# One peeled first step and one loop for the other expert steps, in a mixture-of-experts layer on one core

## The chip, the cores and the metric

The kernel runs on one core of a Trainium2 chip, in one launch. The metric is the device time of a run in microseconds (us). TensorE is called PE, VectorE DVE, ScalarE ACT, GpSimd POOL and SyncE SP. Each engine works through its own program; the programs meet only at counters (semaphores).

## The reference, cut to what matters

One decoder layer is computed for 1024 prompt tokens and 32 sample tokens (1056 rows of 1024 numbers). A mixing part (attention and a short convolution) comes first; then each token is sent to two of 32 experts, and the last rows are normalised. What the change touches is the expert part:

```
hid = silu(t @ w_gate[e]) * (t @ w_up[e])           # 1024 -> 256, twice
out = out + combine[:, e:e + 1] * (hid @ w_down[e]) # 256 -> 1024
```

The reference does this for all tokens and all experts, with a weight `combine` that is zero for 30 of the 32 experts of a token. The kernel gathers, for each expert, only the tokens that chose it.

## The kernel before, in words

The work up to about 800 us (conditioning, projections, convolution, attention, output projection) is the same in both kernels. Then comes the routing stage: DVE works out on the chip which token goes to which expert, and writes a table, `plan`, that every engine reads with register loads. In that stage PE has little to do, and runs blocks of repeated products whose result nobody reads (`keep_running`, line 878 of the profile); they stand in both kernels and are not touched.

**The expert steps.** The chosen tokens are laid out in halves of 64 rows, each half for one expert. A step j takes two halves. The table `plan` gives for each step a code: in which of four weight slots the first half's expert lies, and whether the second half is of the same expert or of the next. There are 27 steps for this input. In a step

- POOL gathers 128 rows of the tokens into `xg` by an indirect DMA (L1825 to L1828), one step ahead;
- PE transposes `xg` (L902, 8 products), and ACT copies the transposes to `xT` (L1195);
- PE multiplies `xT` with the gate and up weights (L934, 32 matmuls); this row of a step is called its gate-up products;
- ACT and DVE make `hid` of it (L1201, L1665, L1667), PE transposes `hid` (L946), ACT copies it to `hidT` (L1206);
- PE multiplies `hidT` with the down weights (L918 and L919, 8 matmuls each), DVE scales the result to `yrow` (L1679), and POOL scatters the rows to memory by an indirect DMA (L1834 to L1837).

PE's order in step j is: gate-up products of j, transposes of the gathered rows of j + 1, down products of j - 1, transposes of `hid` of j. So the down products lie one step behind, and a last set follows after the last step.

**The code of a step.** Which of the four slots holds the weights is known only on the chip, so `in_slots` writes the products eight times, once for each pair of slots, behind a tree of branches; a step runs one of the eight. A step's code on PE is thus long, and how many copies of a step the program holds matters for its size. In the kernel before, `expert_steps` (L345) writes the first two steps out, then a loop (`Fori`, run `mid` = 23 times) for the steps 2 to 24, and then writes the last two steps out. The arguments of a step say whether there is a step before it (`before`: 0 none, 1 the first one, 2 any) and how many steps are left (`left`: 2, 1 or 0): the last step gathers and transposes nothing, the last two start no gather. DVE, ACT and POOL use the same frame for their share of a step.

**What sets the order.** On each engine the order is the written one. SP's queue holds the weight loads: experts 4 to 31 are loaded into the slot of the expert four places earlier, once PE is through with that one's gate-up products (L489, L490, wait on `gu_ps`) or down products (L494, wait on `y_ps`). Three counters pass a step on: `xg_in` (16 for each gather that landed), `y_done` (one for each `yrow`), `y_out` (16 for each scatter that landed). After the steps, SP reads the scattered rows back (L535, after a wait on all of `y_out`), and DVE, ACT and POOL finish nine tiles.

Of the kernel before, what the change touches and what calls it, by code (L numbers as in the profile page):

```python
# [15 lines left out]
ALU = mybir.AluOpType  # L16
# [15 lines left out]
NE = NG * EPG  # L32
# [82 lines left out]
def build(nc, consts, x_prompt, x_sample, cache_k, cache_v, state_conv, page_table, c_prompt, c_sample,  # L115
# [24 lines left out]
    with ExitStack() as ctx:  # L140
# [204 lines left out]
        def expert_steps(eng, step, mid):  # L345

            step(0, 0, 2)
            step(1, 1, 2)
            with eng.Fori(0, mid) as m:
                step(m + 2, 2, 2)  # L350
            step(mid + 2, 2, 1)
            step(mid + 3, 2, 0)
# [32 lines left out]
        def _(sp):  # L385
# [129 lines left out]
            mid = sp.value_load(plan[0:1, MID:MID + 1], min_val=NE // LANES - 4, max_val=MAXS - 4)  # L515
# [12 lines left out]
            sp.wait_ge(W["y_out"], 16 * mid + 64)  # L528
# [30 lines left out]
        def _(pe):  # L559
# [338 lines left out]
            mid = pe.value_load(plan[0:1, MID:MID + 1], min_val=NE // LANES - 4, max_val=MAXS - 4)  # L898
# [6 lines left out]
            def down_products(j, again):  # L905
                code, turn = step_code(pe, j)
                if again:
                    pe.wait_ge(W["y_done"], j)
                pe.wait_ge(W["hidT_sb"], j + 1)

                def products(sa, sb, next_turn):
                    pe.wait_ge(W[f"wdn_in{sa}"], turn >> 1)
                    if sb != sa:
                        pe.wait_ge(W[f"wdn_in{sb}"], (turn >> 1) + 16 * next_turn)
                    for n in range(2):
                        a = slice(512 * n, 512 * n + 512)
                        for c in range(FC):
                            mm(psum[0:LW, 5 + n, :], hidT[:, c, 0:LW], wdn[sa][:, c, a], start=(c == 0), stop=(c == FC - 1))  # L918
                            last = mm(psum[LW:P, 5 + n, :], hidT[:, c, LW:P], wdn[sb][:, c, a], start=(c == 0), stop=(c == FC - 1))  # L919
                    last.then_inc(S["y_ps"], 1)  # L920

                in_slots(pe, code, products)

            def expert_products(j, before, left):
# [14 lines left out]
                if left:  # L939
                    pe.wait_ge(W["xg_in"], 16 * j + 32)  # L940
                    gather_transposes()
                if before:
                    down_products(j - 1, before == 2)
# [9 lines left out]
            down_products(mid + 3, True)  # L953
# [8 lines left out]
        def _(act):  # L962
# [229 lines left out]
            mid = act.value_load(plan[0:1, MID:MID + 1], min_val=NE // LANES - 4, max_val=MAXS - 4)  # L1192
# [4 lines left out]
            def expert_copies(j, before, left):  # L1197
# [4 lines left out]
                if left:  # L1202
                    act.wait_ge(W["xgT_ps"], j + 2)
                    copy_xT()
# [16 lines left out]
        def _(dve):  # L1221
# [397 lines left out]
            link(TS(R["mn"][0:1, 0:1], inc[0:1, NE - 1:NE], float(-3 * LANES - 1), None, ALU.add))  # L1619
# [41 lines left out]
            mid = dve.value_load(plan[0:1, MID:MID + 1], min_val=NE // LANES - 4, max_val=MAXS - 4)  # L1661

            def expert_gates(j, before, left):
# [17 lines left out]
            expert_steps(dve, expert_gates, mid)  # L1681
            weighted_rows(mid + 3, True)
# [23 lines left out]
        def _(pool):  # L1706
# [115 lines left out]
            mid = pool.value_load(plan[0:1, MID:MID + 1], min_val=NE // LANES - 4, max_val=MAXS - 4)  # L1822
# [8 lines left out]
            def scatter_rows(j):  # L1831
                pool.wait_ge(W["y_done"], j + 1)
# [7 lines left out]
            def move_rows(j, before, left):  # L1840

                if left == 2:
                    pool.wait_ge(W["xgT_ps"], j + 2)
                    pool.sem_inc(S["go_on"], 1)
                    gather_rows(j + 2)
                if before:
                    scatter_rows(j - 1)
# [6 lines left out]
            scatter_rows(mid + 3)  # L1854
# [35 lines left out]
```

## Time and profile before

| | |
|---|---|
| three runs | 1265.53, 1269.44, 1269.63 us; median 1269.44 |
| the profiled execution | 1260.67 us, of which the span from the first to the last instruction is 1259.0 |
| mean granted PE clock | 0.924 of full speed |
| busy share of the span | PE 86%, PEld (its weight loads) 54%, DVE 41%, ACT 23%, POOL 15% |
| chain that ended last, by engine | PE 68%, DMA 12%, DVE 8%, "issue" 6%, ACT 4% |
| expert steps | from 853.96 us (first gate-up products) to about 1209 us (last scatter is issued) |

PE is the engine that bounds most of the span, and "issue" is time in which an engine waited for nothing that the profile shows. The program of an engine is itself read from memory in blocks; the profile lists that as an instruction queue: q8 moves packets of 16 KB (0.80 MB in 49 packets over the span).

### The profile page before, as it was taken

The numbers are of one execution on the slowest core, as the hardware profiler recorded it, in microseconds if no ns is written. First come the engines' busy times: TensorE is split into PE (matmuls) and PEld (weight loads), VectorE is DVE, ScalarE is ACT, GpSimd is POOL, SyncE is SP. The second block draws the span as 40 slices with busy tenths as digits, with TensorE's granted clock in tenths as the row PEclk, the third lists the DMA queues.
The fourth block names the chain that finished last, engine by engine and source line by source line (L and its number), as shares of the span: only waits on it lengthen the run. The fifth ranks groups of instructions, "written<-read, shape, count | busy, mean of one in ns | idle before, by whom it ended". The sixth has DMA issues, their size and how long they took to land.

```text
span 1259.0 us, 16296 instructions
## 1 busy us (share of the span) xinstructions
PE 1086.9 (86%) x5645; PEld 682.9 (54%) x5646; DVE 512.1 (41%) x1043; ACT 287.5 (23%) x576; POOL 193.2 (15%) x327
## 2 busy tenths in 40 slices
PE   4789999999996799779897999887999997999920
PEld 0455778899994466555545888453333333333300
DVE  1643353233327877543333544471122221212147
ACT  1422121101104565532323222001111111111112
POOL 1212001100001212003330101001111111122124
PEclk9699999999998999978967999779999998999965
DMA  9998201111102113069855100645749999998146
GB/s 330 306 316 299 54 1 42 46 34 51 45 6 73 36 32 107 1 205 339 293 156 180 51 35 34 281 182 196 261 176 388 375 381 422 387 412 302 47 165 255
DMA packets 69700, 229.85 MB, mean 183 GB/s; under 512 B 12360, under 2 KB 25032, under 8 KB 54266
## 3 DMA queue, kind: packets, MB, share of 16 engines
q1 hardware_dynamic: 53130, 185.35, 39.4%
q0 software_dynamic: 16496, 43.49, 10.3%
q8 instruction: 49, 0.80, 0.3%
q14 instruction: 25, 0.20, 0.1%
HBM read 212.50 MB, written 27.32 MB: 190 GB/s over the span
## 4 chain that ended last, share of the span: by engine, by line
PE 68%; DMA 12%; DVE 8%; issue 6%; ACT 4%; SPq 2%; POOL 1%; POOLq 0%; ACTq 0%; DVEq 0%
PE psum L934 13%; PE psum L567 7%; PE psum L918 6%; DMA wada<-in_w_ada_dram 5%; PE psum L687 4%; PE psum L688 4%; PE psum L689 4%; PE psum L623 3%; PE psum L625 3%; PE psum L624 3%; PE psum L708 3%; DMA wgu<-in_w_up_dram 2%; PE psum L902 2%; PE psum L762 2%; PE psum L717 2%
## 5 line engine op out<-in xcount | busy, mean ns | idle before, releaser
L934 PE MATMUL psum<-wgu,xT 128*64 128x512 f32 x864 | 194.4, 603 | 16.8 <-issue 8.2
L934 PEld LDWEIGHTS psum<-wgu,xT 128*64 128x64 f32 x864 | 61.6, 139 | 129.6 <-issue 126.5
L918 PE MATMUL psum<-wdn,hidT 128*64 128x512 f32 x216 | 98.3, 598 | 6.0 <-issue 5.9
L919 PE MATMUL psum<-wdn,hidT 128*64 128x512 f32 x216 | 98.4, 598 | 0.0
L1665 DVE SCALAR_TENSOR_TENSOR gated<-th,psum 128x256 f32<-128x256 f32 x27 | 11.4, 421 | 208.4 <-ACT th L1201 208.4
L687 PE MATMUL psum<-hTH,wcvH 128*128 128x352 f32 x288 | 93.9, 326 | 2.1 <-DVE wcvL L1282 2.1
L688 PE MATMUL psum<-hTH,wcvL 128*128 128x352 f32 x288 | 93.0, 323 | 0.0
L689 PE MATMUL psum<-hTL,wcvH 128*128 128x352 f32 x288 | 93.0, 323 | 0.0
L623 PE MATMUL psum<-wH,hTH 128*128 128x512 f32 (+1 forms) x216 | 88.5, 410 | 2.4 <-DVE hTL L1271 2.4
L708 PE MATMUL psum<-kT,qz 128*128 128x512 f32 (+3 forms) x192 | 76.7, 512 | 15.2 <-ACT pexp L1071 13.4
L625 PE MATMUL psum<-wH,hTL 128*128 128x512 f32 (+1 forms) x216 | 86.1, 399 | 0.0
L624 PE MATMUL psum<-wL,hTH 128*128 128x512 f32 (+1 forms) x216 | 85.8, 397 | 0.0
L567 PE MATMUL psum<-woutH,mixH 128*128 128x512 f32 (+1 forms) x144 | 59.0, 410 | 8.5 <-DVE mixL L1494 8.5
L1679 DVE TENSOR_TENSOR yrow<-psum,gmul 128x1024 f32<-128x1024 f32 x27 | 33.1, 1224 | 72.2 <-PE psum L919 72.2
L1716 POOL TENSOR_SCALAR small<-small 128x1 f32<-128x1 f32 (+3 forms) x36 | 13.4, 372 | 319.1 <-ACT ajunk L1080 104.0
L1071 ACT ACTIVATE pexp<-psum,small 128x128 f32<-128x128 f32 (+7 forms) x64 | 47.6, 743 | 47.1 <-DVE small L1393 47.0
L708 PEld LDWEIGHTS psum<-kT,qz 128*128 128x128 f32 x192 | 32.6, 197 | 47.4 <-ACT pexp L1071 28.1
L567 PE MATMUL psum<-woutH,mixL 128*128 128x512 f32 (+1 forms) x144 | 57.9, 402 | 0.0
L567 PE MATMUL psum<-woutL,mixH 128*128 128x512 f32 (+1 forms) x144 | 57.9, 402 | 0.0
L918 PEld LDWEIGHTS psum<-wdn,hidT 128*64 128x64 f32 x216 | 27.4, 136 | 55.4 <-issue 53.3
L1201 ACT ACTIVATE th<-psum 128x256 f32<-128x256 f32 x27 | 10.4, 384 | 201.1 <-PE psum L934 201.1
L687 PEld LDWEIGHTS psum<-hTH,wcvH 128*128 128x128 f32 x288 | 54.5, 189 | 2.2 <-DVE wcvL L1282 2.2
(297 smaller groups left out, 1848.1 us busy)
## 6 DMA issues: line engine op xcount, KB each, us to landing
wgu<-in_w_gate_dram SPq DMA_DIRECT2D x32, 1024.0 KB, 10.9
wgu<-in_w_up_dram SPq DMA_DIRECT2D x32, 1024.0 KB, 13.3
wdn<-in_w_down_dram SPq DMA_DIRECT2D x32, 1024.0 KB, 11.4
wada<-in_w_ada_dram SPq DMA_DIRECT2D x24, 1024.0 KB, 8.1
kseq<-in_cache_k_dram SPq DMA_DIRECT2D x64, 256.0 KB, 3.5
vseq<-in_cache_v_dram POOLq DMA_DIRECT2D x64, 256.0 KB, 3.6
yg<-y_scratch SPq DMA_DIRECT2D x16, 512.0 KB, 5.9
wcv<-in_w_in_dram SPq DMA_DIRECT2D x12, 512.0 KB, 3.8
```

The lines of the kernel that those rows point to most:

```text
L567: ins = mm(out, r32(x(c)), r32(w(c)), start=(begin and c == 0 and k == 0), stop=(end and c == chunks - 1 and k == 2))
L623: mm(psum[0:n, 2 + m % 2, :], r32(x), r32(wH[:, c, :]), start=(c == 0), stop=False)
L624: mm(psum[0:n, 2 + m % 2, :], r32(x), r32(wL[blk][:, c, :]), start=False, stop=False)
L625: last = mm(psum[0:n, 2 + m % 2, :], r32(xl), r32(wH[:, c, :]), start=False, stop=(c == DC - 1))
L687: mm(out, r32(wcvH[n % 2][:, c, :]), r32(hTH[:, c, a]), start=(c == 0), stop=False)
L688: mm(out, r32(wcvL[n % 3][:, c, :]), r32(hTH[:, c, a]), start=False, stop=False)
L689: last = mm(out, r32(wcvH[n % 2][:, c, :]), r32(hTL_of(c)[:, a]), start=False, stop=(c == DC - 1))
L708: last = mm(psum[:, 2 * u + a // 512, 0:b - a], qz[i % 2][:, u, h, :], kT[:, h, a:b], start=True, stop=True)
L918: mm(psum[0:LW, 5 + n, :], hidT[:, c, 0:LW], wdn[sa][:, c, a], start=(c == 0), stop=(c == FC - 1))
L919: last = mm(psum[LW:P, 5 + n, :], hidT[:, c, LW:P], wdn[sb][:, c, a], start=(c == 0), stop=(c == FC - 1))
L934: last = mm(psum[lo:lo + LW, 2, :].rearrange("p (g n) -> p g n", g=2), xT[:, c, lo:lo + LW], wgu[s][:, :, c, :], start=(c == 0), stop=(c = ...
L1071: A(pe2[w % 2][:, u, 0:nk], src, ACT.Exp, bias=nm[:, k:k + 1], accum_out=ls[:, k:k + 1]).then_inc(S["exp_done"], 1)
```

## The change

`expert_steps` now writes out one step (step 0) and has one loop, run `mid` times, for all the others; `mid` becomes 26, so there are 27 steps as before. Each step of the loop is the same: it has a step before it, it waits for a gather, transposes and copies the gathered rows, and POOL starts a gather two steps ahead. In the last two steps these gathers (27 and 28) belong to columns of the index table in which no token stands; their products are not used. So that the first down products can hold the same wait as the others, DVE counts `y_done` up by one before its first step, and the waits on `y_done` count one more. DVE still writes out its first two steps; its loop runs `mid` - 1 times.

```diff
         def expert_steps(eng, step, mid):
 
-            step(0, 0, 2)
-            step(1, 1, 2)
+            step(0, False)
             with eng.Fori(0, mid) as m:
-                step(m + 2, 2, 2)
-            step(mid + 2, 2, 1)
-            step(mid + 3, 2, 0)
+                step(m + 1, True)
...
-            def down_products(j, again):
+            def down_products(j):
                 code, turn = step_code(pe, j)
-                if again:
-                    pe.wait_ge(W["y_done"], j)
+                pe.wait_ge(W["y_done"], j + 1)
                 pe.wait_ge(W["hidT_sb"], j + 1)
...
                 in_slots(pe, code, products)
-                if left:
-                    pe.wait_ge(W["xg_in"], 16 * j + 32)
-                    gather_transposes()
+                pe.wait_ge(W["xg_in"], 16 * j + 32)
+                gather_transposes()
                 if before:
-                    down_products(j - 1, before == 2)
+                    down_products(j - 1)
...
-                if left:
-                    act.wait_ge(W["xgT_ps"], j + 2)
-                    copy_xT()
+                act.wait_ge(W["xgT_ps"], j + 2)
+                copy_xT()
...
-            link(TS(R["mn"][0:1, 0:1], inc[0:1, NE - 1:NE], float(-3 * LANES - 1), None, ALU.add))
+            link(TS(R["mn"][0:1, 0:1], inc[0:1, NE - 1:NE], -1.0, None, ALU.add))
...
-            expert_steps(dve, expert_gates, mid)
-            weighted_rows(mid + 3, True)
+            dve.sem_inc(S["y_done"], 1)
+            expert_gates(0, 0)
+            expert_gates(1, 1)
+            with dve.Fori(0, mid - 1) as m:
+                expert_gates(m + 2, 2)
+            weighted_rows(mid, True)
...
-            def move_rows(j, before, left):
-
-                if left == 2:
-                    pool.wait_ge(W["xgT_ps"], j + 2)
-                    pool.sem_inc(S["go_on"], 1)
-                    gather_rows(j + 2)
+            def move_rows(j, before):
+                pool.wait_ge(W["xgT_ps"], j + 2)
+                pool.sem_inc(S["go_on"], 1)
+                gather_rows(j + 2)
                 if before:
                     scatter_rows(j - 1)
```

In PE's program of before, the loop begins behind the second written step; its down products (L918, L919) are followed by the transposes of `hid`, and then by the branch into the loop and the loop's first register load:

```order
L919 MATMUL psum<-wdn_195,hidT 64x512
L369 UNCONDITIONAL_BRANCH
L946 MATMUL psum<-cst,hid 128x128 [waits hid_done]
L946 MATMUL psum<-cst,hid 128x128
L349 UNCONDITIONAL_BRANCH
L349 ISA
L356 TENSOR_LOAD plan
L356 ISA x2
L926 REGISTER_ALU
L367 REGISTER_ALU [waits xT_sb]
```

In the changed program it begins behind step 0, which has gate-up products (now L930) and no down products:

```order
L930 MATMUL psum<-wgu_191,xT 64x512
L366 UNCONDITIONAL_BRANCH
L899 MATMUL psum<-cst,xg 128x128 [waits xg_in]
L899 MATMUL psum<-cst,xg 128x128 x7
L941 MATMUL psum<-cst,hid 128x128 [waits hid_done]
L941 MATMUL psum<-cst,hid 128x128
L348 UNCONDITIONAL_BRANCH
L348 ISA
L353 TENSOR_LOAD plan
L353 ISA x2
L922 REGISTER_ALU
L364 REGISTER_ALU [waits xT_sb]
```

So the entry of the loop moved from between the steps 1 and 2 to between the steps 0 and 1. Over the whole expert part PE's program before holds five copies of the gate-up products and five of the down products (640 and 320 rows), and the changed one two and two (256 and 128 rows).

At the end of PE's last step, before, the register load for the down products follows the gate-up products directly:

```order
L934 MATMUL psum<-wgu_194,xT 64x512
L934 MATMUL psum<-wgu_191,xT 64x512
L369 UNCONDITIONAL_BRANCH
L356 TENSOR_LOAD plan
L356 ISA x2
L367 REGISTER_ALU [waits hidT_sb,y_done]
```

In the changed program the last step is a turn of the loop, with the transposes of a gather in this place:

```order
L930 MATMUL psum<-wgu_191,xT 64x512
L366 UNCONDITIONAL_BRANCH
L935 ISA
L899 MATMUL psum<-cst,xg 128x128 [waits xg_in]
L899 MATMUL psum<-cst,xg 128x128 x7
L353 ISA
L353 TENSOR_LOAD plan
L353 ISA x2
L364 REGISTER_ALU [waits hidT_sb,y_done]
```

Eight products and a wait on `xg_in` came in between.

POOL's program of before has, behind the loop, only scatters (three of them, for the steps 24 to 26):

```order
L349 REGISTER_ALU
L349 COMPARE_AND_BRANCH
L1832 REGISTER_ALU
L1834 ISA [waits y_done]
L1834 COPY sidx<-yidx 128x1
L1837 DMA y_scratch<-yrow,sidx 2112x1024 [waits sidx_done]
```

In the changed program two of these are turns of the loop, each with a gather ahead of its scatter:

```order
L1823 ISA [waits xgT_ps]
L1823 COPY gidx<-xrow 128x1
L1824 REGISTER_ALU
L1826 DMA xg<-h_scratch,gidx 128x1024 [waits gidx_done]
L1830 REGISTER_ALU
L1832 ISA [waits y_done]
L1832 COPY sidx<-yidx 128x1
L1833 REGISTER_ALU
L1835 DMA y_scratch<-yrow,sidx 2112x1024 [waits sidx_done]
```

Two gathers moved in ahead of two scatters on POOL's queue.

## Rows read from the trace of the kernel before

**Rows 1.** The page: DMA queue of PE's program: packets, MB, share of 16 engines.
```profile
q8 instruction: 49, 0.80, 0.3%
```

**Rows 2.** Timeline of PE, steps 0 to 3: start, length, instruction, [idle before <-releaser].
```profile
864.20 7.09 PE L934 MATMUL psum<-wgu,xT 128*64 128x512 f32 x32 [1.26 <-issue]
...
876.05 0.50 PE L946 MATMUL psum<-cst,hid 128*128 128x128 f32 x2
881.16 8.64 PE L934 MATMUL psum<-wgu,xT 128*64 128x512 f32 x32 [4.61 <-issue]
...
894.84 7.09 PE L934 MATMUL psum<-wgu,xT 128*64 128x512 f32 x32
```

**Rows 3.** Timeline of PE, end of step 23 to step 26.
```profile
1162.67 7.09 PE L934 MATMUL psum<-wgu,xT 128*64 128x512 f32 x32
...
1174.36 0.51 PE L946 MATMUL psum<-cst,hid 128*128 128x128 f32 x2
1174.80 7.09 PE L934 MATMUL psum<-wgu,xT 128*64 128x512 f32 x32
1182.91 0.64 PE L918 MATMUL psum<-wdn,hidT 128*64 128x512 f32 x1
...
1186.49 0.51 PE L946 MATMUL psum<-cst,hid 128*128 128x128 f32 x2
1189.33 7.09 PE L934 MATMUL psum<-wgu,xT 128*64 128x512 f32 x32 [2.33 <-issue]
1196.24 0.59 PE L918 MATMUL psum<-wdn,hidT 128*64 128x512 f32 x1
```

**Rows 4.** The chain that ended last: start, length, what.
```profile
863.20 1.00 issue
...
1200.06 1.23 DVE yrow L1679
1201.29 1.44 issue
```

**Rows 5.** Groups of PE from 900 to 1170 us: busy, mean ns | idle before.
```profile
L934 PE MATMUL psum<-wgu,xT 128*64 128x512 f32 x682 | 152.7, 600 | 6.9 <-DMA wgu<-in_w_up_dram 6.9
```

**Rows 6.** Instruction queue, 0 to 850, 850 to 896, 1170 to 1259 us.
```profile
q8 instruction: 32, 0.52, 0.3%
q8 instruction: 9, 0.15, 1.2%
q8 instruction: 8, 0.13, 0.6%
```

**Rows 7.** Instruction queue, 876.5 to 881.2 and 1185.5 to 1189.4 us.
```profile
q8 instruction: 2, 0.03, 2.6%
q8 instruction: 2, 0.03, 2.9%
```

**Rows 8.** Stretches: length, busy by engine, then PEclk, DMA share, GB/s.
```profile
880.00:890.00 10.00, 8.84 (x34) 3.12 (x35) 0.00 (x0) 0.08 (x1) 0.00 (x0) 0.83 0.22 86
920.00:940.00 20.00, 20.00 (x98) 7.50 (x97) 4.18 (x6) 2.42 (x5) 3.66 (x6) 1.00 0.19 69
1186.00:1190.00 4.00, 1.67 (x10) 0.67 (x8) 1.23 (x1) 0.37 (x1) 0.94 (x2) 1.00 0.03 8
```

**Rows 9.** Waits of SP's queue, 840 to 1230 us: total, times, longest.
```profile
SPq L489 <- PE psum L934: 103.0, 10, 28.0
```

**Rows 10.** Instructions on the tile `xg`: the gathers' time from issue to landing.
```profile
DMA to landing us min/median/max: 3.3/6.9/9.5
```

**Rows 11.** Timeline of POOL from 1170 us, of ACT from 1180 us.
```profile
1172.25 1.04 POOL L1828 DMA_INDIRECT xg<-h_scratch,gidx  x1 [0.95 <-POOL gidx L1825]
...
1201.53 0.72 POOL L1834 COPY sidx<-yidx 128x1 int32 x1 [11.29 <-DVE yrow L1679]
...
1183.01 1.01 ACT L1195 COPY xT<-psum 128x1024 f32<-128x1024 f32 x1 [0.61 <-PE psum L902]
1200.32 0.37 ACT L1206 COPY hidT<-psum 128x256 f32<-128x256 f32 x1 [3.48 <-PE psum L946]
```

More of the change, by code:

```diff
@@ L514, in _ @@
                 load_down(e)
-            mid = sp.value_load(plan[0:1, MID:MID + 1], min_val=NE // LANES - 4, max_val=MAXS - 4)
+            mid = sp.value_load(plan[0:1, MID:MID + 1], min_val=NE // LANES - 1, max_val=MAXS - 1)
             for e in range(SLOTS, NE):
@@ L526, in _ @@
             load_down(NE - 1)
-            sp.wait_ge(W["y_out"], 16 * mid + 64)
+            sp.wait_ge(W["y_out"], 16 * mid + 16)
             sp.sem_inc(S["go_on"], 1)
@@ L897, in _ @@
             pe.wait_ge(W["plan_done"], 1)
-            mid = pe.value_load(plan[0:1, MID:MID + 1], min_val=NE // LANES - 4, max_val=MAXS - 4)
+            mid = pe.value_load(plan[0:1, MID:MID + 1], min_val=NE // LANES - 1, max_val=MAXS - 1)
             def gather_transposes():
@@ L922, in down_products, with expert_products @@
                 in_slots(pe, code, products)
-            def expert_products(j, before, left):
+            def expert_products(j, before):
                 code, turn = step_code(pe, j)
@@ L952, in _ @@
             expert_steps(pe, expert_products, mid)
-            down_products(mid + 3, True)
+            down_products(mid)
         def bc(ap, shape, axes):
@@ L1191, in _, with expert_copies @@
             act.wait_ge(W["plan_done"], 1)
-            mid = act.value_load(plan[0:1, MID:MID + 1], min_val=NE // LANES - 4, max_val=MAXS - 4)
+            mid = act.value_load(plan[0:1, MID:MID + 1], min_val=NE // LANES - 1, max_val=MAXS - 1)
             def copy_xT():
                 nc.scalar.copy(xT[:, :, :], psum[:, 0:2, :].rearrange("p b (c n) -> p (b c) n", c=4)).then_inc(S["xT_sb"], 1)
-            def expert_copies(j, before, left):
+            def expert_copies(j, before):
                 act.wait_ge(W["gu_ps"], j + 1)
@@ L1658, in _, with expert_gates @@
             dve.wait_ge(W["rows_in"], 4 * ROWSEMS + 16 * NT + 16)
-            mid = dve.value_load(plan[0:1, MID:MID + 1], min_val=NE // LANES - 4, max_val=MAXS - 4)
-            def expert_gates(j, before, left):
+            mid = dve.value_load(plan[0:1, MID:MID + 1], min_val=NE // LANES - 1, max_val=MAXS - 1)
+            def expert_gates(j, before):
                 dve.wait_ge(W["th_done"], j + 1)
@@ L1821, in _ @@
             pool.wait_ge(W["plan_done"], 2)
-            mid = pool.value_load(plan[0:1, MID:MID + 1], min_val=NE // LANES - 4, max_val=MAXS - 4)
+            mid = pool.value_load(plan[0:1, MID:MID + 1], min_val=NE // LANES - 1, max_val=MAXS - 1)
             def gather_rows(j):
@@ L1831, in scatter_rows @@
             def scatter_rows(j):
-                pool.wait_ge(W["y_done"], j + 1)
+                pool.wait_ge(W["y_done"], j + 2)
                 pool.sem_inc(S["go_on"], 1)
@@ L1853, in _ @@
             expert_steps(pool, move_rows, mid)
-            scatter_rows(mid + 3)
+            scatter_rows(mid)
             for t in range(NT):
```

## The prediction

> **What bounds the kernel now.** The page says that PE bounds most of the span, so I went to the expert steps by PE's timeline, then to the chain that ended last, then to the instruction queue. The reader is to see one thing in the timeline: a step of the loop costs 12.13 us (gate-up products at 1162.67 and again at 1174.80, [rows 3]), and there PE never stops between two steps: the transposes of `hid` at 1174.36 are followed by the next gate-up products 0.44 us later. At two places it does stop. Between step 1 (written out) and step 2 (the loop's first) 876.05 is followed by 881.16, with 4.61 us of "issue" [rows 2]. Between step 25 and step 26 (both written out) 1186.49 is followed by 1189.33, with 2.33 us of "issue" [rows 3]. In the loop from 900 to 1170 us the gate-up products have no such idle time at all; their 6.9 us are waits for weights [rows 5].
>
> What is waited for is the engine's own program. Of 49 packets of the instruction queue [rows 1], 32 land before the expert steps, 9 in the steps 0 to 2 and 8 from 1170 us on [rows 6]; that makes 49, so between 896 and 1170 us, in more than 20 turns of the loop, there is none. And in each of the two gaps there are two packets [rows 7]. I read this so: the first pass through a piece of code may have to wait for it, above all where the branch tree jumps over products that aren't run; a loop that was run once stays loaded.
>
> The first gap has a second price. The gate-up products behind it take 8.64 us instead of 7.09 [rows 2, 3], in a stretch whose mean granted clock is 0.83 [rows 8]: PE stood still for 4.61 us before, and came back at the lower of its two levels, 1.2 of 2.4 GHz, for a part of them. Behind the shorter gap the clock stayed at 1.00 [rows 8].
>
> **The change, part by part.** It takes three of five copies of a step's products out of PE's program. Step 0 stays as it is. Step 1 is now the loop's first turn; its code lies where the code of the written step 1 lay, with the same eight variants, so the packets that it needs come as before, and its gate-up products should start at 864.20 as before [rows 2].
>
> *The turn from step 1 to step 2* is now a jump back to code that step 1 has just run through or past. Before, 876.05 to 881.16 is 5.11 us; a turn of the loop takes 0.44 us; the difference is -4.67 us. What bounds it: 0 if a jump back waits like the entry, -4.67 if it is like all others. I take -4.67, because the turn from step 2 to step 3 in the kernel before was also the loop's first jump back, and it cost nothing: step 3 starts at 894.84 with no idle time [rows 2]. With the gap goes the slow clock: 8.64 to 7.09 is -1.55 us (0 if some gap stays that is long enough to lower the clock).
>
> *The turn from step 25 to step 26* becomes a turn of the loop: 1186.49 to 1189.33 is 2.84 us, less 0.44, which is -2.40 us.
>
> *The last step's transposes* are new work on PE. From gate-up products to down products step 25, with transposes, takes 1182.91 - 1174.80 = 8.11 us, step 26, without, 1196.24 - 1189.33 = 6.91 us [rows 3]: +1.20 us, all of it on the path, since PE has nothing else there. They wait for gather 27, which POOL now starts in step 25. In step 24 POOL's gather was issued at 1172.25 [rows 11]; the slowest of 27 took 9.5 us to land [rows 10], which gives 1181.75, and the gate-up products of the next step end at 1174.80 + 7.09 = 1181.89. So even the slowest is in time, by 0.14 us, and at the end the weights are all loaded. Cover gone, it would cost the part that is late.
>
> *POOL's two gathers* (27 and 28) stand ahead of the scatters of rows 24 and 25. POOL waited 11.29 us for `yrow` before the scatter at 1201.53 [rows 11]; a gather keeps it for its 1.04 us and about 1.2 us of preparation after the transposes, so it is done some 2 us before that `yrow`: 0. Without that cover only the last scatter would count. *ACT's extra copy* of 1.01 us falls where ACT idles 3.48 us before the copy of `hidT` [rows 11]: 0. *The wait on `y_done`* in the first down products is satisfied by DVE's extra count, which is made before `hid` of step 0 exists: 0. DVE's program has the same peeled steps and loop entry as before: 0.
>
> *The last down products* keep their 1.44 us of "issue" behind `yrow` [rows 4]. They are one step's branch tree behind a wait, like the 1.00 us between the copy of `xT` at 863.20 and step 1's gate-up products [rows 4]; their code is still behind the loop, and a first pass. I leave both as they are.
>
> The sum is -4.67 - 1.55 - 2.40 + 1.20 = -7.42 us.
>
> *Is it given back to the weights?* Later, gate-up products wait 6.9 us for weights [rows 5], so a PE that comes earlier could wait longer. But from 920 to 940 us the DMA engines are at 0.19 [rows 8]: everything issued is in, and SP is waiting for PE, up to 28.0 us [rows 9], to free the next slot. What comes after is started by PE's progress, so it moves with it. The 6.22 us of the front are kept and the 6.9 us of waits stay. The reading back at the end starts from the last scatter and moves too.
>
> Here the Trainium skill speaks against the change. Its page "Runtime: NRT & Kernel Launch", section "Instruction fetch mechanics", says that a taken branch whose target isn't in the window of two pages of 16 KiB has to fetch the target before it goes on, and that kernels therefore prefer full unrolling where they can. For a first pass this case's trace agrees (two packets in each gap, 4.61 and 2.33 us). For the loop it doesn't: more than 20 turns without one packet. The same section gives TensorE 128 KiB of instruction memory, which fits that. By the rule for the loop, the changed kernel would pay at every turn; by the rows it pays at none.
>
> **The rivals.** *B, the price belongs to the loop's entry and moves with it.* The branch into the loop now follows step 0 directly. If a loop's entry costs 4.61 us wherever it stands, PE, which would be free at 864.20 - 1.26 = 862.94, starts step 1 at 867.55, +3.35, and the slow clock comes with it, +1.55: the gain is 2.52 us. For it: the larger gap stands just there. Against: the gap at 1187 has no loop near it, and packets too [rows 7]. 1269.44 - 2.52 = 1266.9.
>
> *C, the weights take the front's gain.* Then only -2.40 + 1.20 = -1.20 stays: 1268.2. For it: 6.9 us of waits for weights. Against: the DMA share of 0.19, above.
>
> *D, slower: the new loop doesn't stay loaded.* It begins at another place within the 16 KB blocks. If it took one block more than can be held, each of 25 jumps back would pay a gap of 2.33 to 4.61 us, which is 58 to 115 us: about 1320 to 1377. The change loses from 7.42 / 25 = 0.30 us for a turn on. Against: loop and step are as long as before, and the old loop stayed.
>
> **How the numbers follow.** The profiled execution took 1260.67 us; with -7.42 it would be 1253.25. The three runs before are at a median of 1269.44, 8.77 above it, and 4.10 apart; stalls of PE's own program are the same in each, so I take the same 7.42 off: 1262.0. Chances: the forecast 0.69, B 0.14, C 0.09, D 0.04, and 0.04 for the rest (a late gather 27, a scatter behind it). The low end is 1262.0 less the 4.10 by which runs differ, and less the 1.26 of a wait in step 1 should that go as well: 1256.6, so 1256. The high end takes in B and, but for 0.2, C: 1268. A measurement of this kernel can tell about 0.3%, which is 3.8 us. Faster by more: the forecast, but for a little, and a third of B, together 0.73; within: the rest of B, C and a part of the rest, 0.20; slower: D and what is left, 0.07.
>
> **What would show it.** In the profile after, the instruction queue should have some 10 packets fewer: from 1170 us on, two copies of a step and the last down products (448 product rows of the program) took 8 packets, 56 rows for each, and three copies are 576 rows. So I expect about 39 in all, and none in the last turns of the loop. Step 1's gate-up products should start within 1 us of the old place, step 2's some 0.44 us after the transposes of `hid` and with a length of 7.09, and step 26 without idle time before it, with eight transposes behind its gate-up products. Wrong is the forecast if "issue" of several us stands before step 1 (B), if waits for weights grow to 13 us (C), or if packets come in all turns (D).

## The result, and the profile after the change

The changed kernel takes 1255.82 us (median of 20 runs, 1247.09 to 1262.34), the kernel before in the same comparison 1262.76 us (20 runs, 1255.19 to 1273.00). The ratio is 0.9935, with an interval of 0.9912 to 0.9959, so the change is a gain of 0.65% or 8.2 us (5.2 to 11.1). Two later comparisons of the same two kernels gave 0.9921 [0.9896, 0.9947] and 0.9912 [0.9881, 0.9943].

The forecast was a gain of 7.42 us, and 1262.0 us in a range of 1256 to 1268. The difference between the medians is 6.94 us; the time itself is 6.2 us below the predicted one and 0.18 us below the range. So the gain came about as forecast and the level didn't. The profiled execution of the changed kernel took 1253.37 us, where the sum, taken from the profiled execution before, gave 1253.25; how far that is luck is said below.

First the instruction queue, from the page, then the same queue from 850 to 896 us and from 1170 us on (packets, MB, share):

```profile
q8 instruction: 39, 0.64, 0.2%
...
q8 instruction: 6, 0.10, 0.9%
q8 instruction: 1, 0.02, 0.1%
```

They answer to [rows 1, 6]: 39 packets were expected and 39 came, the 32 before the steps as they were, 6 for 9 in the first steps and 1 for 8 at the end. Between 896 and 1170 us there is again none.

The timeline of PE (start, length, instruction, idle before and what ended it), steps 1 to 4 and then 25 to the last down products:

```profile
861.78 8.75 PE L930 MATMUL psum<-wgu,xT 128*64 128x512 f32 x32 [1.43 <-issue]
...
875.14 0.51 PE L941 MATMUL psum<-cst,hid 128*128 128x128 f32 x2
875.57 7.09 PE L930 MATMUL psum<-wgu,xT 128*64 128x512 f32 x32
...
888.26 7.09 PE L930 MATMUL psum<-wgu,xT 128*64 128x512 f32 x32
...
900.38 7.09 PE L930 MATMUL psum<-wgu,xT 128*64 128x512 f32 x32
...
1167.65 7.09 PE L930 MATMUL psum<-wgu,xT 128*64 128x512 f32 x32
...
1179.34 0.51 PE L941 MATMUL psum<-cst,hid 128*128 128x128 f32 x2
1179.78 7.09 PE L930 MATMUL psum<-wgu,xT 128*64 128x512 f32 x32
1186.80 1.16 PE L899 MATMUL psum<-cst,xg 128*128 128x128 f32 x8
1187.88 0.64 PE L914 MATMUL psum<-wdn,hidT 128*64 128x512 f32 x1
...
1191.47 0.51 PE L941 MATMUL psum<-cst,hid 128*128 128x128 f32 x2
1194.33 0.64 PE L914 MATMUL psum<-wdn,hidT 128*64 128x512 f32 x1 [2.35 <-issue]
```

Both gaps of [rows 2, 3] are gone: the turn from step 1 to step 2 takes 875.57 - 875.14 = 0.43 us, that from step 25 to 26 takes 0.44. Step 26 has its eight transposes now, and its down products come 8.10 us after its gate-up products, for 6.91 before. Two things didn't come as forecast. Step 1's gate-up products, with 1.43 us of idle time before them (1.26 before), take 8.75 us where they took 7.09. And they start at 861.78, 2.42 us ahead of the old place where the forecast allowed 1 us; that is the earlier start of the stage, below.

Two stretches of the same trace (length, busy time by engine, then granted clock, DMA share, GB/s) show why:

```profile
860.00:865.00 5.00, 3.57 (x10) 1.17 (x12) 0.00 (x0) 0.87 (x2) 1.01 (x1) 0.68 0.95 393
920.00:935.00 15.00, 15.00 (x77) 5.88 (x77) 4.69 (x9) 2.89 (x5) 3.53 (x6) 1.00 0.26 90
```

The clock that [rows 8] show below 1.00 at step 2 is below 1.00 at step 1 now (0.68). From 920 us on it is 1.00, with the DMA engines at 0.26 (1.00 and 0.19 before).

To see where the time went, five more rows: the first copy of `xT`, with which the stage begins, and the last `yrow`, with which it ends, before (L1195, L1679) and after (L1190, L1673), and of the kernel before the start of step 4.

```profile
852.30 1.01 ACT L1195 COPY xT<-psum 128x1024 f32<-128x1024 f32 x1 [35.05 <-PE psum L902]
908.25 7.09 PE L934 MATMUL psum<-wgu,xT 128*64 128x512 f32 x32
1206.59 1.23 DVE L1679 TENSOR_TENSOR yrow<-psum,gmul 128x1024 f32<-128x1024 f32 x1 [4.38 <-PE psum L919]
```

```profile
849.72 1.01 ACT L1190 COPY xT<-psum 128x1024 f32<-128x1024 f32 x1 [35.05 <-PE psum L899]
1198.11 1.22 DVE L1673 TENSOR_TENSOR yrow<-psum,gmul 128x1024 f32<-128x1024 f32 x1 [4.29 <-PE psum L915]
```

Between the starts of gate-up products (and the last `yrow` as the end), before and after:

| stretch | before us | after us | difference |
|---|---|---|---|
| first `xT` to step 1 | 11.90 | 12.06 | +0.16 |
| step 1 to 2 | 16.96 | 13.79 | -3.17 |
| step 2 to 3 | 13.68 | 12.69 | -0.99 |
| step 3 to 4 | 13.41 | 12.12 | -1.29 |
| step 4 to 25 | 266.55 | 267.27 | +0.72 |
| step 25 to 26 | 14.53 | 12.13 | -2.40 |
| step 26 to last `yrow` | 17.26 | 18.33 | +1.07 |
| sum | 354.29 | 348.39 | -5.90 |

The stage became 5.90 us shorter. The span fell by 7.3 (1259.0 to 1251.7): the stage began 2.58 us earlier, with no edit ahead of it on its path, and what follows the last `yrow` took 53.6 us for 52.4. In the two other profiles of the changed kernel the stage takes 344.35 and 347.68 us, so that the mean of three is 346.8, 7.5 less than in the one profile before; but the three lie 4.0 us apart.

The weights took nothing back. The gate-up products from 900 us on still wait for them, 5.8 us in all for the 6.9 of [rows 5], and SP still waits for PE up to 27.6 us [rows 9]. Behind the longest of these waits step 16's products are slow in both kernels (9.78 us, and 8.59 before), so what the shorter wait gives the slower products take. The group of PE (busy, mean ns | idle before) and SP's wait (total, times, longest):

```profile
L930 PE MATMUL psum<-wgu,xT 128*64 128x512 f32 x672 | 151.5, 604 | 5.8 <-DMA wgu<-in_w_up_dram 5.8
```

```profile
SPq L486 <- PE psum L930: 98.1, 10, 27.6
```

The new work on the other engines is hidden, as POOL's and ACT's last rows show; they answer to [rows 11]:

```profile
1189.26 1.04 POOL L1826 DMA_INDIRECT xg<-h_scratch,gidx  x1 [0.86 <-POOL gidx L1823]
1193.14 0.72 POOL L1832 COPY sidx<-yidx 128x1 int32 x1 [2.84 <-DVE yrow L1673]
...
1187.99 1.01 ACT L1190 COPY xT<-psum 128x1024 f32<-128x1024 f32 x1 [0.62 <-PE psum L899]
1192.01 0.37 ACT L1200 COPY hidT<-psum 128x256 f32<-128x256 f32 x1 [3.01 <-PE psum L941]
```

After gather 28 POOL still waits 2.84 us for `yrow`; after the extra copy ACT still waits 3.01 us. Gather 27 was in time: the last eight transposes, at 1186.80, have no idle time before them, and the slowest gather takes 9.5 us to land, as in [rows 10]. And the chain that ended last has the same "issue" behind `yrow` as in [rows 4], 1.41 for 1.44 us:

```profile
1191.68 1.24 DVE yrow L1673
1192.91 1.41 issue
```

### The profile page after: what moved, and what is told of

It reads as the page before. It is cut to its first block, busy times and chain, and to the rows that moved or that the text cites. A ratio compares the mean times of both kernels' runs of the same rounds, so it can differ in the third digit from the quotient of the medians.

```text
span 1251.7 us, 16396 instructions
## 1 busy us (share of the span) xinstructions
PE 1086.8 (87%) x5653; PEld 680.4 (54%) x5654; DVE 512.0 (41%) x1043; ACT 288.2 (23%) x577; POOL 196.5 (16%) x331
## 3 DMA queue, kind: packets, MB, share of 16 engines
q0 software_dynamic: 16784, 43.50, 10.3%
## 4 chain that ended last, share of the span: by engine, by line
PE 70%; DMA 11%; DVE 8%; issue 5%; ACT 4%; POOL 1%; SPq 1%; POOLq 0%; ACTq 0%; DVEq 0%
PE psum L930 14%; PE psum L564 7%; PE psum L914 7%; DMA wada<-in_w_ada_dram 6%; PE psum L684 4%; PE psum L685 4%; PE psum L686 4%; PE psum L620 3%; PE psum L622 3%; PE psum L621 3%; PE psum L759 3%; PE psum L705 3%; PE psum L899 2%; PE psum L714 2%; ACT pexp L1066 2%
## 5 line engine op out<-in xcount | busy, mean ns | idle before, releaser
L930 PE MATMUL psum<-wgu,xT 128*64 128x512 f32 x864 | 195.7, 607 | 8.9 <-DMA wgu<-in_w_up_dram 5.8
L930 PEld LDWEIGHTS psum<-wgu,xT 128*64 128x64 f32 x864 | 61.1, 139 | 123.2 <-issue 120.3
L705 PE MATMUL psum<-kT,qz 128*128 128x512 f32 (+3 forms) x192 | 77.5, 519 | 15.1 <-ACT pexp L1066 13.4
L1673 DVE TENSOR_TENSOR yrow<-psum,gmul 128x1024 f32<-128x1024 f32 x27 | 33.1, 1225 | 73.2 <-PE psum L915 70.5
L759 PE MATMUL psum<-cst,kseq 128*128 128x128 f32 x256 | 47.3, 342 | 12.3 <-ACT kTh L1111 8.4
```

The costliest lines, as they stand in the source:

```text
L705: last = mm(psum[:, 2 * u + a // 512, 0:b - a], qz[i % 2][:, u, h, :], kT[:, h, a:b], start=True, stop=True)
L759: last = tr(psum[:, 4 + n % 2, P * c:P * c + P], kseq[half % 3][:, n % 4, P * c:P * c + P], ident)
L930: last = mm(psum[lo:lo + LW, 2, :].rearrange("p (g n) -> p g n", g=2), xT[:, c, lo:lo + LW], wgu[s][:, :, c, :], start=(c == 0), stop=(c = ...
```

## The experiments

The theory: a written copy of a step pays for its own code on its first pass (packets, a stall, then the clock), while the loop pays once and then stays loaded. Rivals: the loop's entry has a price wherever it stands; or jumps back cost something as well. The diffs are against the changed kernel and show the core; the same edit stands for all engines.

**One half of the change at a time.** First the front alone: the loop begins at step 1, but the last two steps are written out as before.

```
-            step(0, False)
+            step(0, False, 2)
...
-                step(m + 1, True)
+                step(m + 1, True, 2)
+            step(mid + 1, True, 1)
+            step(mid + 2, True, 0)
```

> The changed kernel, but the last two steps are written out again as before (no gather in them, no transposes in the last). Theory (a first pass through code waits for its packets, a turn of the loop does not): no idle time before step 2, some 2.3 us of issue before step 26 again, and 8.1 us less 1.2 us from gate-up to down products in step 26. The instruction queue has 39 packets plus two copies of a step (384 rows at 56 a packet, about 7): 46. From the first gate-up products of step 0 to the start of the last yrow it took 352.6 us in the kernel before and 346.7 in the changed one: expected 347.9 (346.7 - 1.2 + 2.4), give or take 1.5 for the clock and late gathers. Time against before: -6.2 us of 1262.8, ratio 0.995. Rival (the price belongs to a loop's entry): the gap of 4.6 us stands before step 1 in this kernel; it did not in the changed kernel, so it is not expected here either.

It took 1259.01 us (12 runs), 0.9953 [0.9932, 0.9974] of before, with 46 packets. PE's timeline at steps 1, 2 and 26 (L932 gate-up, L944 transposes of `hid`):

```profile
857.80 8.78 PE L932 MATMUL psum<-wgu,xT 128*64 128x512 f32 x32 [1.46 <-issue]
...
871.90 7.09 PE L932 MATMUL psum<-wgu,xT 128*64 128x512 f32 x32 [0.19 <-issue]
...
1173.54 0.51 PE L944 MATMUL psum<-cst,hid 128*128 128x128 f32 x2
1176.23 7.09 PE L932 MATMUL psum<-wgu,xT 128*64 128x512 f32 x32 [2.19 <-issue]
```

The front gap is gone, and the gap of 2.2 us is back where the written copies are, far from any loop's entry.

Then the tail alone: steps 0 and 1 written, the loop from step 2 to the end.

```
+            step(1, True)
-            with eng.Fori(0, mid) as m:
-                step(m + 1, True)
+            with eng.Fori(0, mid - 1) as m:
+                step(m + 2, True)
```

> The changed kernel, but step 1 is written out beside step 0, so the loop runs over the steps 2 to 26. Theory: the gap of some 4.6 us of issue before step 2 is back, often with gate-up products of step 2 at the lower clock for a part (8.6 instead of 7.1 us), and the end is as in the changed kernel: no idle time before step 26. Packets of the instruction queue: 39 plus one copy (192 rows at 56, about 3.4): 42 or 43. From step 0's gate-up products to the last yrow: 352.6 - 1.2 = 351.4 us, give or take 1.5. Time against before: -1.2 us, ratio 0.999. Rival (what the change gives comes from the end, or from elsewhere): this kernel would show most of the 6 us.

It took 1260.29 us (12 runs), 0.9981 [0.9957, 1.0005], with 42 packets. The front gap is back, with a slow clock behind it (9.22 us), and the end runs without one:

```profile
871.74 0.51 PE L942 MATMUL psum<-cst,hid 128*128 128x128 f32 x2
876.61 9.22 PE L931 MATMUL psum<-wgu,xT 128*64 128x512 f32 x32 [4.37 <-issue]
...
1182.35 0.51 PE L942 MATMUL psum<-cst,hid 128*128 128x128 f32 x2
1182.79 7.09 PE L931 MATMUL psum<-wgu,xT 128*64 128x512 f32 x32
```

The gains of the halves, 0.47% and 0.19%, add up to 0.66%; the whole change gave 0.65%. That the two agree so closely is luck: each half is known to about 0.2%, and the tail alone can't be told from no gain. The stage of this one profile, 354.67 us, is no shorter than before (354.29). The turn from step 25 to 26 did lose its 2.40 us, but from step 26 to the last `yrow` it took 20.02 us, for 17.26 before: of the 2.76 more, 1.07 are in the changed kernel too (the table), and 1.69 are slow last down products, on which more below.

**More copies.** If each written copy pays on its first pass, four written steps must cost more than two; if it is the loop's entry, the price only moves.

```
+            for k in range(1, 4):
+                step(k, True)
-            with eng.Fori(0, mid) as m:
-                step(m + 1, True)
+            with eng.Fori(0, mid - 3) as m:
+                step(m + 4, True)
```

> The changed kernel with the steps 0 to 3 written out and the loop from step 4. Theory (first pass): the steps 2, 3 and 4 each meet code that has not been loaded, so there are gaps of 2.3 to 4.6 us before or within each of them, 7 to 14 us in all against the changed kernel, and the packets are 39 + 10 = 49. Rival (loop entry): one gap of 4.6 us, before step 4 alone, and 4.7 us in all. Time: theory 1263 to 1270 where the changed kernel has 1255.8; rival 1260.5.

It took 1274.59 us (6 runs), 1.0077 [1.0050, 1.0103]: slower than the kernel before. PE's timeline, from step 1 to step 6 (L932 gate-up, L916 down, L901 transposes of `xg`):

```profile
865.29 8.78 PE L932 MATMUL psum<-wgu,xT 128*64 128x512 f32 x32 [1.25 <-ACT xT L1192]
883.94 9.79 PE L932 MATMUL psum<-wgu,xT 128*64 128x512 f32 x32 [4.76 <-issue]
...
911.86 1.09 PE L916 MATMUL psum<-wdn,hidT 128*64 128x512 f32 x1 [4.77 <-issue]
918.28 7.09 PE L932 MATMUL psum<-wgu,xT 128*64 128x512 f32 x32
927.57 1.15 PE L901 MATMUL psum<-cst,xg 128*128 128x128 f32 x8 [2.20 <-issue]
...
934.35 7.09 PE L932 MATMUL psum<-wgu,xT 128*64 128x512 f32 x32 [1.14 <-issue]
946.48 7.09 PE L932 MATMUL psum<-wgu,xT 128*64 128x512 f32 x32
```

Its 49 packets are 10 more than the changed kernel's: 9 come from 850 to 896 us, for 6, and 7 from 896 to 960 us, for none. The two long stalls are in written copies; the loop's first turn, from 918.28 on, has 2.20 us in it and 1.14 at its jump back, and from step 5 to step 6 (934.35 to 946.48) a turn is 12.13 us again. The stage takes 368.05 us, about 20 more than in the changed kernel, for an expected 7 to 14; 18.3 of it lie between the starts of step 1 and step 5, and 1.7 are slow last down products. The mechanism holds, its price was put too low.

**Does the loop stay loaded because it is small?** I made its code longer and left what it runs as it is: the tree of branches leads to two, three and four copies of each of the eight variants of the gate-up products.

```
-                    sa, far = divmod(lo, 2)
+                    sa, far = divmod(lo % (2 * SLOTS), 2)
...
-            choose(0, 2 * SLOTS)
+            choose(0, 2 * SLOTS * copies)
...
-                in_slots(pe, code, products)
+                in_slots(pe, code, products, 2 if before else 1)
```

> The changed kernel, with the loop's tree of gate-up products written with 16 instead of 8 variants; the 8 more are never chosen. The loop's code on TensorE grows from 192 product rows (about 3.4 packets of 16 KB) to 320 (about 5.7). Theory (a loop that was run once stays loaded, up to a size; the Trainium skill gives TensorE 128 KiB, eight such packets): about 41 packets in all, none from 900 us to the end of the loop, and the time of the changed kernel within 3 us, but for a gap of some 3 us more in the first turns, where the jump over the unused variants is longer. Rival (only two packets' worth, 32 KB, is ever held and turns pay): the changed kernel would already have shown packets in all turns; it showed none, so no.

> The same with 32 variants of the gate-up products in the loop: 576 product rows, about 10.3 packets of 16 KB, which is more than the eight that the Trainium skill's 128 KiB would hold. Theory (rival D of the prediction, forced): packets of the instruction queue in every turn. If a turn pays one gap of 2.3 to 4.6 us: 60 to 120 us slower than the changed kernel; if everything between has to pass through in order, 10 packets at about 3.2 us each, less the 12.1 us of a step: some 20 us a turn and 520 us. If the whole loop stays loaded all the same: no packets, and the time of the changed kernel.

The code of a step has four bits here, so 16 variants are the most there can be, and the second kernel (4 in place of 2) became the same as the first: one program, measured twice. It took 1262.62 and 1261.78 us (8 runs each), 0.9985 [0.9954, 1.0016] and 0.9987 [0.9958, 1.0015], which is 8 to 9 us more than the changed kernel beside it (1253.40), where a gap of some 3 us was expected. Both have 41 packets, none of them between 900 and 1170 us. Most of the loss is in the first turn, which takes 19.65 and 19.54 us for the changed kernel's 12.59 to 13.82. Here is the second; PE jumps over more code that it hasn't run, and has the slow clock behind the stall (1.97 us for the transposes, 1.16 without):

```profile
875.46 1.97 PE L899 MATMUL psum<-cst,xg 128*128 128x128 f32 x8 [4.31 <-issue]
```

With more bits let through (`v & 63` in place of `v & 15`) three and four copies could be made.

> The changed kernel, with the loop's tree of gate-up products written with 24 instead of 8 variants, the 16 more never chosen: 448 product rows in the loop, about 8 packets of 16 KB. (The run that was meant to have 32 variants had 16: the builder leaves out branches that a code of four bits can't take. Here six bits of the code are kept.) Theory: a loop that was run once stays loaded up to a size. If the size is the Trainium skill's 128 KiB, eight packets, this is just at it: either no packets after the first turn and a loss of some 9 us against the changed kernel (one more long jump in the first turn than with 16 variants), or packets in each turn.

> The same with 32 variants: 576 product rows in the loop, about 10.3 packets, more than eight. Theory (rival D of the prediction, forced): packets in every turn. If a turn pays one gap of 2.3 to 4.6 us: 60 to 120 us slower than the changed kernel; if all of the loop has to pass in order, some 20 us a turn: 520 us slower. If the loop stays loaded all the same: about 47 packets in all, none after the first turn, and 12 to 15 us slower.

Three copies: 1267.19 us (8 runs), 1.0027 [0.9997, 1.0057], 42 packets, none between 900 and 1170 us, and one stall in the first turn:

```profile
880.74 1.97 PE L899 MATMUL psum<-cst,xg 128*128 128x128 f32 x8 [8.51 <-issue]
```

Four copies: 1714.51 us (2 runs), 1.3530 [1.3392, 1.3667], some 459 us more than the changed kernel. Of this kernel the queue in all, PE's largest wait from 900 to 1600 us (total, times, longest), two rows of its turns, and the stretch as a whole:

```profile
q8 instruction: 268, 4.39, 1.3%
```

```profile
PE psum L899 <- issue: 234.6, 23, 15.7
```

```profile
926.32 8.41 PE L930 MATMUL psum<-wgu,xT 128*64 128x512 f32 x32 [3.40 <-issue]
...
1489.28 8.53 PE L930 MATMUL psum<-wgu,xT 128*64 128x512 f32 x32 [4.55 <-issue]
```

```profile
900.00:1600.00 700.00, 361.86 (x1326) 142.70 (x1324) 66.76 (x114) 40.27 (x68) 54.59 (x90) 0.75 0.40 144
```

By the prediction's estimate of 56 product rows for a packet the loops have 192, 320, 448 and 576 rows, or 3.4, 5.7, 8.0 and 10.3 packets from end to end. (How much of that is held at a time isn't shown: three copies add 4.6 packets of code but only 3 packets to the queue, since the added variants are jumped over.) Up to 8.0 a later turn brings no packet and takes 12.13 us. At 10.3 there are 229 packets more than in the changed kernel, about 9 for each of 26 turns, and a turn takes some 31 us (18 turns from 926.32 to 1489.28). That is rival D's cliff; the changed kernel stands well away from it. A packet is 16.4 KB (4.39 MB by 268), so 8 of them are 131 KB; by the estimate above, the limit lies between loops of that length and of 10.3 packets. This agrees with the Trainium skill, "Advanced Engine Details and Errata", section "ISA Cache", where it gives TensorE 128KB. What it says two lines further on, "Only 2 cache lines!", doesn't agree, for TensorE, with loops of 3.4 to 8 packets that run without a fetch; the measurement decides.

**The slow clock at step 1.** PE was given work (`keep_running`, products that nobody reads) in step 0's two waits.

```
+                else:
+                    keep_running(1)
...
+                if not before:
+                    keep_running(1)
```

> The changed kernel with two more of the repeated products on TensorE in step 0: one behind the transposes of the gathered rows, one behind the transposes of hid (0.82 us each, into 0.3 and 1.4 us of idle time). In the changed kernel's profile step 1's gate-up products took 8.75 us instead of 7.09, with the granted clock at 0.68 from 860 to 865 us, though the idle time before them was only 1.43 us. If that idle time is what lowers the clock: 7.09 us here and up to 1.66 us less in all. If the clock falls for what lies further back (the routing stage), step 1 stays at some 8.7 us. If it is chance where it falls, one look shows 7.09 or 8.7 and proves little. Time against the changed kernel: -1.7 to +0.4 us, too small for the runs to tell; the row of step 1 is what counts.

> The changed kernel with the two more repeated products in step 0, once more, beside the changed kernel in the same call. So far step 1's gate-up products were slow (8.7 us) in three of six kernels with 1.2 to 1.5 us of idle time before them, and in neither of two where that time was filled. If the idle time decides, they take 7.09 us here. Time against the changed kernel: half of 1.7 us on average, 0.8 us, which the runs can't tell.

1252.44 us (6 runs), 0.9906 [0.9873, 0.9939], and in the repeat 1255.01 (12 runs), 0.9929 [0.9900, 0.9958]. In both, step 1's products took 7.09 us; of the first:

```profile
860.53 7.09 PE L930 MATMUL psum<-wgu,xT 128*64 128x512 f32 x32 [0.29 <-issue]
```

In time they can't be told from the changed kernel. Over all profiles, the next kernel's among them, with idle time of 1.25 to 1.97 us left before step 1, its products took 8.46 to 8.78 us in six (the changed kernel twice, the front alone, four written steps, three and four copies) and 7.09 in five (before, the changed kernel once, the tail alone, two copies twice); with the idle time filled, 7.09 in all three. So about every second execution pays 1.4 to 1.7 us there: five of eight with step 1 in the loop, one of three with it written out, too few to say whether the change makes it likelier. That filling prevents it fits three of three, which is too few to call it shown.

There is a pattern that the idle time alone doesn't give. Just before the steps PE runs a block of 14 repeated products, in which the granted clock comes up from its lower level. Where step 1 took 8.46 us or more, this block took 8.32 to 8.89 us (six profiles); where step 1 took 7.09, it took 7.89 to 8.16 (four of five), and only the tail alone (8.66) breaks it. With the waits filled, two of three had a block as long as that (8.73 and 8.49) and still 7.09 at step 1. So what the clock did just ahead may decide, and not chance; this was seen in the profiles afterwards, and no run tests it.

The same price stands at a second place, which the sum left as it was: the last down products. Of the 13 profiles whose loop stays loaded, nine have some of them slow, behind 2.20 to 2.37 us of idle time (2.28 to 2.45 in the four others); the first profile of the changed kernel doesn't, its third does:

```profile
1190.84 0.63 PE L914 MATMUL psum<-wdn,hidT 128*64 128x512 f32 x1 [2.35 <-issue]
...
1192.17 1.05 PE L914 MATMUL psum<-wdn,hidT 128*64 128x512 f32 x1
```

```profile
1190.00:1195.00 5.00, 4.16 (x14) 1.56 (x16) 0.34 (x1) 0.00 (x0) 1.40 (x2) 0.72 0.10 37
```

From step 26's gate-up products to the last `yrow` that is 20.03 us, for 18.33 in the changed kernel's two other profiles. Both kernels with only the waits filled pay it too (19.97 and 20.03). The one profile of the kernel before doesn't (17.26), that of the front alone, with the old last steps, pays a part (18.61); whether the change makes it likelier is open.

**The last step's transposes left out.** The loop's transposes stand under a branch that the last turn doesn't take, so nothing that is used is missing; the edit for the clock is in it too.

```
-                gather_transposes()
+                if before:
+                    with pe.If(j < mid):
+                        gather_transposes()
+                    with pe.If(j > mid - 1):
+                        pe.sem_inc(S["xgT_ps"], 1)
```

> The changed kernel with the two more repeated products of step 0 (as in the run before) and with a branch in the loop around the eight transposes of a gather: the last turn skips them, and TensorE counts xgT_ps up instead; the wait on xg_in and the other engines' work stay. The term +1.20 us of the prediction should go: in the last turn 6.9 us from gate-up to down products instead of 8.1. Cost: two more branches in each turn. Theory: TensorE's sequencer is ahead of its products in a turn, so they cost nothing where the gather is in time: from xT's first copy to the last yrow 347.0 us, where the run with the two products alone had 348.1. Rival: each branch is paid in each turn, 26 times 0.1 to 0.2 us, 2.6 to 5.2 us in all, and the turns take 12.2 to 12.3 us instead of 12.13.

1255.69 us (12 runs), 0.9929 [0.9904, 0.9955]: nothing more. The stage took 348.75 us, for an expected 347.0. Most turns still take 12.13 us, so the two added branches cost nothing in those. The last turn, from gate-up products to the transposes of `hid` (L949), did lose what it should:

```profile
1184.98 7.09 PE L930 MATMUL psum<-wgu,xT 128*64 128x512 f32 x32
1195.43 0.51 PE L949 MATMUL psum<-cst,hid 128*128 128x128 f32 x2
```

That is 10.45 us, against 1191.47 - 1179.78 = 11.69 in the changed kernel. But PE's idle time of "issue" in front of down products is 7.7 us from 850 us on, where the three profiles of the changed kernel have 4.8 to 5.7; in one of these turns the transposes wait for their gather too (1.08 us), in the others no row shows that it was late. One profile doesn't show whether the branch or chance did that.

**The changed kernel again**, beside the copies and beside the filled waits:

> The changed kernel once more, unchanged, on the chip and beside the runs of this call. For the level: 1255.8 us in the first 20 runs, so between 1252 and 1259 for the median here. For the clock: if step 1's slow gate-up products (8.75 us) come of the 1.4 us of idle time before them, they are there again; if it is chance, about an even one.

> The changed kernel, unchanged, beside the run with the filled idle time. Step 1's gate-up products at 7.1 or 8.7 us, about even. Median between 1252 and 1259 us.

1253.40 and 1253.88 us (10 runs each), with the ratios given at the beginning. The profile of the second shows the slow clock at step 1 (8.78 us), the first doesn't (7.09), both with 1.43 us of idle time before it.

**Where the runs' spread begins.** One kernel's runs lie up to 18 us apart (1255.19 to 1273.00 before). A good part of that is there before the expert steps begin. The first copy of `xT` in the kernel with the front alone, and in the one with two copies; both run the same work up to it:

```profile
845.71 1.01 ACT L1193 COPY xT<-psum 128x1024 f32<-128x1024 f32 x1 [35.55 <-PE psum L901]
```

```profile
859.09 1.01 ACT L1190 COPY xT<-psum 128x1024 f32<-128x1024 f32 x1 [35.04 <-PE psum L899]
```

They are 13.4 us apart, and the twelve other profiles lie between them, in no order that follows the edits. What causes it wasn't tried and stays open.

## Why the prediction was right about the gain and wrong about the time

- **The step that failed** is the one from the gain to the time: "The three runs before are at a median of 1269.44 ... so I take the same 7.42 off: 1262.0", with a low end from the 4.10 us by which those three differ. Twenty runs of the same kernel have a median of 1262.76 and a spread of 17.8 us, so the level was 6.68 us too high. 1262.76 - 7.42 = 1255.34, against 1255.82 measured. In the later comparisons the medians of the kernel before are 1264.10 to 1266.05 us, so against any of them the three runs were high, by 3.4 to 6.7 us. The prediction had seen that the profiled execution was 8.77 us below the median and took that as the execution's oddity; 1260.67 was nearer to the median of this comparison than the median of three was. The repeats of the changed kernel (1253.40, 1253.88) lie lower still, so its 1255.82 wasn't low by chance.
- **Turn 1 to 2, -4.67:** right. 0.43 us in place of 5.11. The doubt was whether a jump back waits as an entry does; in this profile it doesn't. Elsewhere a loop's first jump back waited at most 0.62 us (two copies) and 1.14 us (four written steps), and later ones not at all up to 8.0 packets.
- **The slow clock, -1.55:** mis-sized. Step 2 came back to 7.09 us, but step 1 took 8.75 (+1.66). The prediction kept step 1 "as before" from one profile, in which its clock happened to hold; of three profiles of the changed kernel two show it slow. So this profile gained nothing by the term, and another gains all of it. The last down products, which the prediction left as they were, can pay the same price: 1.70 us in one of the three.
- **Turn 25 to 26, -2.40, and the last transposes, +1.20:** right, at -2.40 and +1.19.
- **Nothing for POOL, ACT, the wait on `y_done` and the last "issue":** right, by the rows of POOL, ACT and the chain above.
- **What the sum didn't have:** turns that are longer than 12.13 us for other reasons: "issue" before down products (with a late gather in front in step 20, of both kernels, 0.41 us), and waits for weights with slow products behind them. Step 3 of the kernel before lost 13.41 - 12.13 = 1.28 us; in the changed profile 0.56 us is lost in step 2, and the turns from step 4 to 25 took +0.72 in all. That the profiled executions differ by 7.30, and not by the stage's 5.90, is the earlier start of the stage less the longer end, which are hardly work of the change: the end takes 53.7 us too in the kernel with the old last steps. So the agreement to 0.12 us is luck in good part. The mean of three profiles, -7.5 for the stage, agrees with the sum, but rests on one profile before and on three that lie 4.0 us apart; the two gaps, term by term, are what shows that the sum had the right mechanism.
- **Rivals.** B (the loop's entry has the price) is refuted: the loop follows step 0, and 1.43 us of idle time stand before step 1, not 4.61. C (the weights take the gain) is refuted by 5.8 us of waits for 6.9. D is real as a mechanism, but the limit lies between loops of some 8.0 and 10.3 packets, and the loop here has 3.4. The Trainium skill's rule in "Runtime: NRT & Kernel Launch", section "Instruction fetch mechanics", that kernels prefer full unrolling where they can, because a taken branch to code outside the two loaded pages forces a fetch, agrees with first passes only: here three more written steps took the kernel from 0.65% faster than before to 0.77% slower.

No kernel tried is faster than the changed one by more than its interval.

## What to carry to other kernels

Count the instruction queue's packets by stretch: a branching step that is written out pays for its own code the first time through, in stalls of 2 to 5 us and a slower clock behind them, while a loop pays once, as long as all of it stays loaded; beyond that size every turn pays. Forecast a gain as a difference or a ratio, and take the level it is applied to from many runs: three runs of a kernel whose runs lie 18 us apart can miss its median by almost the whole effect that is asked for.

## What the runs showed of the hardware

- TensorE's program stays loaded in loops whose code is up to some 8.0 packets of 16.4 KB long (estimated from 56 product rows a packet), and the next size tried, some 10.3, fetches about 9 packets in every turn: a turn goes from 12.13 to some 31 us, and the mean granted clock from 900 to 1600 us is 0.75 (1.00 from 920 to 935 us in the changed kernel). At 8.0 packets the price is still paid once: the first turn takes 23.37 us, 8.51 of it one stall, and later ones 12.13. Between 8.0 and 10.3 nothing was tried.
- Code that is jumped over isn't free the first time. With the same work in a turn, idle time in the first turn went from none with 8 variants to 4.31 us with 16, 8.51 us with 24 and 11.46 us with 32 in front of the same transposes.
- The lower clock came behind idle times of 1.25 to 2.37 us, but not always: at step 1 in six of eleven profiles (8.46 to 8.78 us for 7.09), at the last down products in nine of thirteen. What decides isn't known from these runs.
